# A two-layer decoder trunk: FFN steps 1 and 2 take the joined up product, and step 1's gate gets other banks

## The diff under test

`JOINED` goes from 3 to 1: steps 1 and 2 of each layer take the joined form. Step 1 keeps banks 6 and 7 for its value and uses banks 2 and 3 for its gate; all other joined steps use 6, 7, 4, 5 as before. Step 2's gate product waits for the taps of step 0, which are read from banks 4 and 5. The waits that stood ahead of step 3 go.

```diff
--- before.py
+++ after.py
@@ -129,7 +129,7 @@
 
 SUM_CREDIT = 4
 
-JOINED = 3
+JOINED = 1
 
 
 def build(nc, x, w_in, short_conv_w, cmp_pe, cmp_w1, cmp_b1, cmp_w2, cmp_b2, head_norm_g, w_out, ln1_g, ln1_b,
@@ -232,7 +232,11 @@
         CMP_BANK, CONV_BANK, NORM_BANK, HEADS_BANK = 4, (4, 5, 4, 5, 5, 5), (3, 5), ((4, 4), (7, 6))
 
         XT_BANK, MIX_BANK, X1T_BANK, ROWS_BANK, FFN_BANK = (4, 6), ((3, 4), (0, 1)), (4, 2), (6, 0), ((0, 1), (2, 3))
-        JOINED_BANK = (6, 7, 4, 5)
+
+        def joined_bank(s, i):
+
+            return (6, 7, 2, 3)[i] if isinstance(s, int) and s == JOINED else (6, 7, 4, 5)[i]
+
         bank = [ctx.enter_context(nc.psum_tensor(f"bank{i}", [P, 512], fp32)) for i in range(8)]
 
 
@@ -608,7 +612,7 @@
                                 act.wait_ge(up_half, sums_before(L, s) // 2 + v + 1)
                             else:
                                 unit_used(act, L, *u)
-                            nc.scalar.activation(up_y[:, 2 * v + c, :], bank[JOINED_BANK[2 * v + c]][:, SEQ:2 * SEQ],
+                            nc.scalar.activation(up_y[:, 2 * v + c, :], bank[joined_bank(s, 2 * v + c)][:, SEQ:2 * SEQ],
                                                  ACT.Copy).then_inc(up_low, 1)
                         act.wait_ge(up_sum, SUM_CREDIT + sums_before(L, s) + 2 * v + 2)
                     for c in range(2):
@@ -1119,7 +1123,7 @@
                         for c in range(2):
                             dve.wait_ge(up_low, sums_before(L, s) + 2 * v + c + 1)
                             y = up_y[:, 2 * v + c, :]
-                            V.tensor_tensor(y, y, bank[JOINED_BANK[2 * v + c]][:, 0:SEQ], ALU.add).then_inc(up_sum, 1)
+                            V.tensor_tensor(y, y, bank[joined_bank(s, 2 * v + c)][:, 0:SEQ], ALU.add).then_inc(up_sum, 1)
                         taps(v, 1)
                         taps(v, 2)
                 else:
@@ -1557,16 +1561,14 @@
             def up(L, s, odd, value, gate):
 
                 if joined(s):
-                    if isinstance(s, int) and s == JOINED:
-                        pe.wait_ge(fy_done, FY_CREDIT + 2 * (L * STEPS + s - 1))
                     for v, u in enumerate((value, gate)):
                         wait_unit(L, *u)
                         wh, wl = w_view(L, u[0], KT)
                         for c in range(2):
-                            if isinstance(s, int) and s == JOINED and v == 1 and c == 0:
-                                pe.wait_ge(fy_done, FY_CREDIT + 2 * (L * STEPS + s))
+                            if isinstance(s, int) and s == JOINED + 1 and v == 1 and c == 0:
+                                pe.wait_ge(fy_done, FY_CREDIT + 2 * (L * STEPS + s - 1))
                             pe.wait_ge(up_sum, SUM_CREDIT + sums_before(L, s) - 4 + 2 * v + c + 1)
-                            dst = bank[JOINED_BANK[2 * v + c]]
+                            dst = bank[joined_bank(s, 2 * v + c)]
                             for k in range(KT):
                                 pe.matmul(dst[:], wh[:, k, P * c:P * (c + 1)], xx[:, k].rearrange("p a n -> p (a n)"),
                                           start=k == 0, stop=False)
```

## The program it belongs to

```python
u = _causal_dwconv(x @ w_up[i], ffn_conv_w[i]) + ffn_conv_b[i]      # width 3, 2 * 2816 columns
val, gate = u[..., :D_FF], u[..., D_FF:]
x = _layer_norm(ALPHA * x + (jax.nn.silu(gate) * val) @ w_down[i], ln2_g[i], ln2_b[i])
```

## The kernel as it stood

| | us |
|---|---|
| median of three runs | 665.4 (665.23 to 665.61) |
| the profiled execution | 665.84 |
| its span | 664.0 |
| TensorE busy (PE) | 651.1 (98%) |
| VectorE busy (DVE) | 509.1 (77%) |
| ScalarE busy (ACT) | 373.7 (56%) |

### Its profile

One profiled execution on the slowest core, in us unless ns is written; L12 is line 12 of the kernel. 1 busy time (PEld: TensorE's weight loads), 2 busy tenths in 40 slices (PEclk: granted clock), 3 DMA queues, 4 the chain that ended last, 5 costly groups with the idle time before them and its releaser, 6 DMA issues.

```text
span 664.0 us, 11013 instructions
## 1 busy us (share of the span) xinstructions
PE 651.1 (98%) x4218; PEld 574.2 (86%) x4218; DVE 509.1 (77%) x755; ACT 373.7 (56%) x574; POOL 88.9 (13%) x46
## 2 busy tenths in 40 slices
PE   8999999999999999999999999999999999999995
PEld 5899998889988888888888999987899888888884
DVE  4686678887987777777785766888879777777756
ACT  5665546626856666666447646562477666666630
POOL 0000002020651111110000000031026311111001
PEclk9999999999999999999999999999999999999998
DMA  9992423625885555555365451336386555565301
GB/s 291 311 300 83 164 92 125 216 103 195 268 298 181 191 194 182 196 192 164 116 190 171 147 191 65 127 106 230 108 267 244 191 190 190 190 190 192 123 0 64
DMA packets 87401, 116.83 MB, mean 176 GB/s; under 512 B 5230, under 2 KB 73536, under 8 KB 87360
## 3 DMA queue, kind: packets, MB, share of 16 engines
q1 hardware_dynamic: 85920, 111.85, 50.5%
q10 hardware_dynamic: 1440, 4.41, 1.8%
HBM read 115.21 MB, written 1.05 MB: 175 GB/s over the span
## 4 chain that ended last, share of the span: by engine, by line
PE 86%; DVE 7%; DMA 2%; POOL 2%; ACT 1%; issue 1%; DVEq 0%; SPq 0%; POOLq 0%; ACTq 0%
PE bank L1571 18%; PE bank L1319 16%; PE bank L1320 15%; PE bank L1321 15%; PE bank L1574 9%; PE bank L1402 2%; PE bank L1377 2%; POOL mroot L791 2%; DMA raw<-in_w_up 2%; PE bank L1416 1%; PE bank L1340 1%; PE bank L1418 1%; PE bank L1389 1%; DVE stats L1077 1%; DMA x_tok<-in_x 1%
## 5 line engine op out<-in xcount | busy, mean ns | idle before, releaser
L334 DVE TENSOR_TENSOR ring_lo<-raw,ring_hi 128x2048 fp32r<-128x2048 f32 x98 | 223.5, 2284 | 21.7 <-ACT ring_hi L321 21.4
L321 ACT ACTIVATE ring_hi<-raw 128x2048 fp32r<-128x2048 f32 x100 | 190.9, 1910 | 18.2 <-DMA raw<-in_w_in 7.6
L1571 PE MATMUL bank<-xx,ring_hi 128*128 128x512 f32 x512 | 127.8, 391 | 0.0
L1571 PEld LDWEIGHTS bank<-xx,ring_hi 128*128 128x128 f32 x512 | 93.1, 189 | 17.3
L1319 PE MATMUL bank<-xx,ring_hi 128*128 128x256 f32 x320 | 94.0, 294 | 0.0
L795 POOL COPY step_par<-ffn_par 128x16 f32 (+1 forms) x22 | 63.9, 2912 | 215.8 <-DVE work L1112 215.8
L1320 PE MATMUL bank<-xx,ring_hi 128*128 128x256 f32 x320 | 90.5, 283 | 0.0
L1321 PE MATMUL bank<-xx,ring_lo 128*128 128x256 f32 x320 | 90.4, 283 | 0.0
L1112 DVE SCALAR_TENSOR_TENSOR work<-conv_o,step_par,work 128x254 f32<-128x254 f32 (+1 forms) x128 | 56.2, 480 | 38.4 <-ACT work L615 37.2
L1319 PE MATMUL bank<-ring_hi,hT 128*128 128x512 f32 x192 | 75.6, 394 | 0.0
L1320 PE MATMUL bank<-ring_lo,hT 128*128 128x512 f32 x192 | 74.9, 390 | 0.0
(11 more groups left out here) (193 smaller groups left out, 947.0 us busy)
## 6 DMA issues: line engine op xcount, KB each, us to landing
raw<-in_w_up SPq DMA_DIRECT2D x44, 1024.0 KB, 5.2
raw<-in_w_down SPq DMA_DIRECT2D x22, 1024.0 KB, 5.3
raw<-in_w_in SPq DMA_DIRECT2D x21, 1024.0 KB, 5.2
raw<-in_cmp_w SPq DMA_DIRECT2D x8, 1024.0 KB, 5.6
raw<-in_w_out SPq DMA_DIRECT2D x8, 1024.0 KB, 4.9
qkv<-in_ln_g ACTq DMA_DIRECT2D x4, 512.0 KB, 4.5
qkv<-in_ln_b ACTq DMA_DIRECT2D x4, 512.0 KB, 6.0
raw<-in_w_in SPq DMA_DIRECT2D x2, 512.0 KB, 5.2
```

The source lines that it names most:

```text
L321: nc.scalar.activation(ring_hi[slot_of(L, u)][:], raw[raw_of(L, u)][:], ACT.Copy).then_inc(hi_done, 1)
L334: eng.tensor_tensor(ring_lo[slot_of(L, u)][:], raw[raw_of(L, u)][:], ring_hi[slot_of(L, u)][:].bitcast(fp32), ALU.subtract).then_inc(split ...
L1571: pe.matmul(dst[:], wh[:, k, P * c:P * (c + 1)], xx[:, k].rearrange("p a n -> p (a n)"), start=k == 0, stop=False)
```

## Timing with the edit

Run time went up by 1.9%.

| | before | after |
|---|---|---|
| median of three runs, us | 665.4 (665.23 to 665.61) | 678.3 (677.12 to 679.26) |
| the profiled execution, us | 665.84 | 677.12 |
| its span, us | 664.0 | 675.3 |
| TensorE products | 4218 | 4090 |

The changed kernel is slower: the ratio is 1.0189, with a 95% interval from 1.0173 to 1.0205, or 12.9 us by the medians. In the kernels of the experiments the numbers of the joined products are up to two higher; 1647 is the product that keeps TensorE busy.

A forecast was written before the change was run, and what follows sets the result against it. The prediction took TensorE to bound the FFN: 665.4 - 1.7 (joined form) + 8.6 (stalls) = 672.3, with a little for restarting the pipeline 672.6 us. Range 671.0 to 676.0; faster 0.04, same 0.02, slower 0.94.

The forecast's parts named there:

- The main cause: At step 2, TensorE waits for bank 6, filled by step 1, until its first bank is summed; 8.6 us in sum.
- The length of the waits: TensorE's stalls at step 2: 4.0 us in layer 0 and 4.6 us in layer 1.
- the term for the clock behind a standstill: TensorE's clock may stay lower after a 4 us standstill; unpriced, about 3 us left for it in the upper bound.
- The gain of the joined form: Steps 1 and 2 of each layer: 11.14 us each instead of 11.56, about 4 x 0.41 = 1.7 us saved.
- No further stall: Behind step 2's waits VectorE's lag shrinks, so TensorE stalls no more; the lost time cannot be won back.

## Looking back

### Why the prediction was wrong

**The main cause was named, and it holds.** The prediction put the loss down to TensorE waiting at step 2 for a bank that step 1 has just filled, because the sum that empties it stands at the end of VectorE's queue. That is where the changed kernel loses: step 2 waits 4.10 us in layer 0 and 4.29 us in layer 1 for VectorE's first sum, 8.4 us in all. With step 1 in four banks of its own the kernel took 666.2 us, against 678.3 with the shared bank and 665.4 before. With one weight split of VectorE moved behind the sums the waits fell to 2.97 and 2.98 us and the kernel took 673.5 us.

**The length of the waits was right.** 4.0 and 4.6 us were forecast from VectorE's rows of the kernel before, 4.10 and 4.29 came. VectorE's order ahead of the sum was the same, so its times could be carried over; only TensorE's arrival had to be moved.

**The step that failed is the term for the clock behind a standstill.** The prediction said that the clock might sit at its lower level for a while behind a standstill of 4 us, that no row of the kernel before priced this, gave it nothing in the sum and about 3 us at the upper end. The granted clock fell to 0.50 and 0.53, the level of 1.2 GHz, behind both waits; there step 2 took 13.85 and 12.73 us instead of 11.14, 4.3 us more in that execution, the quickest of the three that were timed. That is the term that was missing: 672.6 and 4.3 make 676.9, and this execution took 677.1 us. Where the other two lost another 1.2 and 2.1 us was not traced. With 16 products that nothing reads, put in to keep TensorE busy in the wait, and the wait itself left in, the kernel took 673.7 us: the clock was 1.00 behind both waits, and the time was 4.6 us below the 678.3 of the changed kernel and about 1 us above the 672.6 forecast. The page "TensorE: Matmul & The Clock Gate" of the Trainium skill says, in the section "What's actually happening", that half rate is the state of an idle array and that activity lifts it; the trace agrees, with 0.50 right behind layer 0's wait and 1.00 in the window that begins 8.3 us later.

**The gain of the joined form was overrated.** 0.41 us per step was forecast, 1.7 in all. With separate banks two steps took 22.43 us in place of 23.11 on TensorE, so 0.34 us each, 1.4 in all. The step that gave the 11.14 us comes right behind a down product, and its first eight products took 1.81 us from start to start; in steps 1 and 2 they took 1.93 and 1.84, which is the 0.15 us by which 22.43 exceeds twice 11.14.

**"No further stall" holds for the changed kernel, where the long first wait lets VectorE catch up.** Behind step 2 its trace shows no other wait of TensorE for a sum; VectorE's first sum for step 2 was done some 6.5 us before step 3 began. With separate banks, and so without that wait, VectorE has next to no room: a joined step, with two weight splits in it, takes 12.96 us of it (8.73 plain) and 11.2 us of TensorE, and steps 1 and 2 have no down product between them. TensorE then waited at step 3, 0.18 us in layer 1 and 1.84 us in layer 0; of the 1.84 some 1.7 us came from a weight load that took 7.27 us in place of 5.84 and put VectorE's queue back. That execution took 668.99 us; why the median with separate banks, 666.2 us, was still 0.8 above before was not traced. Moving one more split to step 2 in that kernel ended the wait at step 3 in layer 1, but also made a later weight load start 9 us later; TensorE waited at step 4 (1.96 and 1.93 us), and the kernel took 668.7 us. That the joined form in steps 1 and 2 can make the whole kernel faster was not shown.

**Sum, in the profiled execution.** From the start of step 1 to down 0 the two layers take 6.3 and 5.3 us more than before, 11.6 together: waits 8.4, less 1.4 for the shorter form, which leaves 4.6 (2.85 and 1.72) for the products at the lower clock and the restart. The spans differ by 11.3 us.

### What to carry to other kernels

Before two successive steps share an output bank, look up where the instruction that empties it stands in its engine's queue: the wait is the end of that queue less the arrival of TensorE, and here it could be read from the trace of the kernel before to a few tenths of a microsecond. Add to such a wait the products at the lower clock behind it: where the clock fell, the step behind the wait took 1.6 to 2.8 us more than 11.14, and the largest of these stood behind a wait of 2.98 us. Products that nothing reads, put into the wait, gave back 4.6 us of 678.3. The Trainium skill, "Perfetto Trace Analysis", section "Optimizing Tensor Performance", advises to rotate independent product groups through different banks so that emptying one overlaps the next; here the shared bank cost 12.1 us of 678.3 (666.2 with separate ones).

### What the runs showed of the hardware

The length of a standstill alone did not decide whether TensorE's clock fell. Behind waits of 4.10 and 4.29 us it was at 0.50 and 0.53, behind one of 2.98 us at 0.50, but behind one of 2.97 us in the same execution it stayed at 1.00; behind one of 1.84 us it fell to 0.53, and behind waits of 1.96 and 1.93 us in another kernel it was at 1.00, and the first eight products took 2.06 and 2.09 us. Where it fell, the lower level lasted 3.4 us in layer 1 of the changed kernel (505.38 to 508.77) and over 5.2 us in layer 0 (175.15 to 180.40), which fits the spread of its three times, 677.1 to 679.3 us, where the kernel before had 0.4 us; that the spread comes from this was not shown. The same weight load, 1 MB ahead of VectorE's step 0 in layer 0, took 5.84 us in the changed kernel and 7.27 and 7.70 us in the two kernels with separate banks, though it was issued before any changed instruction ran; what delayed it was not shown.
